# The second weight unit in 512-column pieces between the x tiles, taken by TensorE with k outside

## The edit

Unit 1 is stored and loaded as unit 0 was: in four pieces of 128 x 512, 256 KB each, one behind each of the x tiles 4 to 7. ScalarE and VectorE treat piece k right behind x tile k for all eight k. TensorE takes unit 1 with k outside, waiting for its four pieces one by one. The block of two 1024-column conversions for unit 1 is gone; the squares stand behind the pieces. Counts of waits and the numbers of the units in the weight array follow (`raw_uses`, `high_count`, `low_count`, `wts[u - 2]`). The cut diff:

```diff
-FIRST_PIECES = tuple((i * 512, (i + 1) * 512) for i in range(4))
+FIRST_PIECES = tuple((i // 4, i % 4 * 512, i % 4 * 512 + 512) for i in range(KT))
...
-    return piece + 1 if u == 0 else len(FIRST_PIECES) + len(PIECES) * (u - 1) + piece + 1
+    return 4 * u + piece + 1 if u < 2 else 8 + len(PIECES) * (u - 2) + piece + 1
...
-    return 2 * (u // PARTS + 1) + (2 if u % PARTS == 0 else 0)
+    return 2 * (u // PARTS + 1) + (2 if u % PARTS < 2 else 0)
...
                 eng.dma_start(XT[:, k], xt_in[k]).then_inc(E(f"x_in{k}"), 16)
-                if k < len(FIRST_PIECES):
-                    c0, c1 = FIRST_PIECES[k]
-                    eng.dma_start(raw[:, 0, c0:c1], w0_in[k]).then_inc(E(f"first_in{k}"), 16)
-            unit(1)
+                u, c0, c1 = FIRST_PIECES[k]
+                eng.dma_start(raw[:, u, c0:c1], w0_in[k]).then_inc(E(f"first_in{k}"), 16)
             unit(2)
...
                 act(xgh[:, k], XT[:, k], AF.Copy, scale=PRM(GM + k)).then_inc(E("xh_ready"), 1)
-                if k < len(FIRST_PIECES):
-                    eng.wait_ge(E(f"first_in{k}"), 16)
-                    high_piece(0, *FIRST_PIECES[k])
-                else:
-                    square(k - len(FIRST_PIECES))
-            high(1)
-            for k in range(KT - len(FIRST_PIECES), KT):
+                eng.wait_ge(E(f"first_in{k}"), 16)
+                high_piece(*FIRST_PIECES[k])
+                if k >= 4:
+                    square(k - 4)
+            for k in range(4, KT):
                 square(k)
```

More of the change, by code:

```diff
@@ L104, in raw_uses @@
 def raw_uses(u):
-    return sum(RAW_PLACES[v][0] == RAW_PLACES[u][0] for v in range(1, u + 1))
+    return sum(RAW_PLACES[v][0] == RAW_PLACES[u][0] for v in range(2, u + 1))
 def pool_cols(u):
@@ L366, in unit @@
                     eng.wait_ge(E("v_rows_out"), 16)
-                eng.dma_start(raw_unit(u), wts[u - 1]).then_inc(E(f"raw_in{place}"), 16)
+                eng.dma_start(raw_unit(u), wts[u - 2]).then_inc(E(f"raw_in{place}"), 16)
             eng.dma_start(prm[:], prm_in).then_inc(E("prm_in"), 16)
@@ L858, in _ @@
                 stt(xgl[:, k], XT[:, k], PRM(GM + k), xgh[:, k].bitcast(F32), MUL, SUB).then_inc(E("xl_ready"), 1)
[L859 to L865, removed]
+                eng.wait_ge(E("hi_ready"), k + 1)
+                make_low(eng, *FIRST_PIECES[k]).then_inc(E(f"lo_ready{k // 4}"), 1)
+                if k > 4:
+                    add_square(k - 4)
+            for k in range(4, KT):
                 add_square(k)
@@ L1258, in values @@
                 u = U_V + 2 * hf + part
+                if hf == 0:
+                    h, l = wh[:, u], wl[:, u]
+                    for kk in range(4):
+                        eng.wait_ge(E(f"lo_ready{u}"), kk + 1)
+                        for t in range(4):
+                            o = value_tile(hf, part, t, kk, h, l)
+                            if part == 1 and kk == 3 and t < 3:
+                                o.then_inc(E("mid_unit"), 1)
+                    end_unit(o)
+                    return
                 h, l = unit_in(u)
                 for t in range(4):
-                    if hf == 0 and part == 0:
-                        break
                     if hf == 1 and part == 0 and t == 3:
@@ L1268, in values @@
                         o.then_inc(E("mid_unit"), 1)
[L1269 to L1274, removed]
                 end_unit(o)
@@ L1597 @@
                         g["w_ffn_out"][0])
-    first_unit = np.ascontiguousarray(wts[0].reshape(P, len(FIRST_PIECES), -1).transpose(1, 0, 2))
+    first_units = np.ascontiguousarray(wts[0:2].reshape(2, P, 4, -1).transpose(0, 2, 1, 3).reshape(KT, P, -1))
     gates = np.ascontiguousarray(np.stack([g["lru_w_a"][0], g["lru_w_x"][0]]).transpose(2, 0, 1, 3))
@@ L1621 @@
         maps.append({
-            "wts": wts[1:], "w0": first_unit, "xt": np.ascontiguousarray(_channels(win).transpose(1, 0, 2)),
+            "wts": wts[2:], "w0": first_units, "xt": np.ascontiguousarray(_channels(win).transpose(1, 0, 2)),
             "xo": np.ascontiguousarray(np.concatenate([win[PRE:], win[0:NS]])),
```

## What the kernel has to compute

```python
xn = _rmsnorm(x, n_mix_pre)
proj = xn @ w_in                       # (512 positions, 1024) @ (1024, 8192)
q, fp, iv, og, lx, ly, ga, gb = jnp.split(proj, idx, axis=-1)
...
vh = iv.astype(f32).reshape(B, T, HG_HEADS, HG_DV)
o, S_new = _hgrn2(qh, kk, vh, logf, S0.astype(f32), chunk)
```

## Where the time went without the edit

| | us |
|---|---|
| median of 3 runs | 398.46 (396.93 to 398.57) |
| the profiled execution | 400.63 |
| its span, slowest core (core 4) | 398.8 |
| spans of the eight cores | 393.8 to 398.8 |
| PE busy | 371.3 (93%) |
| VectorE busy | 326.3 (82%) |
| ScalarE busy | 264.9 (66%) |

### Its profile

One profiled execution on the slowest core, in us unless ns is written; L12 is line 12 of the kernel. 1 busy time (PEld: TensorE's weight loads), 2 busy tenths in 40 slices (PEclk: granted clock), 3 DMA queues, 4 the chain that ended last, 5 costly groups with the idle time before them and its releaser, 6 DMA issues.

```text
span 398.8 us, 5033 instructions; the slowest of 8 cores (393.8 to 398.8 us)
## 1 busy us (share of the span) xinstructions
PE 371.3 (93%) x1792; PEld 263.0 (66%) x1792; DVE 326.3 (82%) x498; ACT 264.9 (66%) x368; POOL 81.7 (20%) x106
## 2 busy tenths in 40 slices
PE   1979999999999999998879999699989999999993
PEld 1858888888888888865556658366555656565662
DVE  2789226679989799699799999689979999898983
ACT  4764433485375575277897895867779877778781
POOL 0008101100102002019454253266410000000010
PEclk9989999999999999999998999899998999999999
DMA  7994633203202311379999995999996999999961
GB/s 178 330 310 161 210 107 106 106 2 105 106 2 106 107 21 84 107 198 313 331 335 321 344 329 192 313 316 316 329 339 200 291 317 358 332 339 342 341 282 33
DMA packets 14643, 89.31 MB, mean 224 GB/s; under 512 B 1982, under 2 KB 2366, under 8 KB 4378
## 3 DMA queue, kind: packets, MB, share of 16 engines
q1 hardware_dynamic: 13834, 85.50, 64.2%
q0 software_dynamic: 784, 3.49, 2.7%
HBM read 87.08 MB, written 1.90 MB: 223 GB/s over the span
## 4 chain that ended last, share of the span: by engine, by line
PE 76%; DMA 8%; DVE 6%; ACT 5%; issue 3%; SPq 2%; DVEq 0%; ACTq 0%
PE bank L1367 29%; PE bank L1307 22%; DMA raw<-in_wts 8%; PE gra L1515 8%; PE bank L1252 3%; ACT wh L497 3%; PE gra L1252 3%; PE gix L1252 3%; DVE wl L298 3%; PE gra L1345 2%; PE gix L1345 2%; PE bank L1332 1%; SPq L371 1%; PE gra L1422 1%; ACT conv_mem L676 1%
## 5 line engine op out<-in xcount | busy, mean ns | idle before, releaser
L298 DVE TENSOR_TENSOR wl<-raw,wh 128x1024 fp32r<-128x1024 f32 (+2 forms) x88 | 102.4, 1199 | 28.9 <-ACT wh L497 28.6
L497 ACT ACTIVATE wh<-raw 128x1024 fp32r<-128x1024 f32 (+1 forms) x88 | 86.6, 1031 | 45.4 <-PE bank L1307 22.7
L1367 PE MATMUL bank<-wh,turned 128*66 128x512 f32 x272 | 87.6, 404 | 3.9 <-issue 3.0
L1367 PEld LDWEIGHTS bank<-wh,turned 128*66 128x66 f32 x272 | 37.5, 140 | 29.6 <-issue 6.4
L1367 PE MATMUL bank<-wl,turned 128*66 128x512 f32 x136 | 54.5, 401 | 0.0
L1307 PE MATMUL bank<-xgh,wh 128*128 128x512 f32 x128 | 52.2, 408 | 0.0
L1307 PE MATMUL bank<-xgh,wl 128*128 128x512 f32 x128 | 49.9, 390 | 0.0
L1307 PE MATMUL bank<-xgl,wh 128*128 128x512 f32 x128 | 49.9, 390 | 0.0
L298 DVE TENSOR_TENSOR wl<-xt,wh 128x1024 fp32r<-128x1024 f32 (+1 forms) x32 | 38.3, 1229 | 1.9 <-ACT wh L497 1.7
L497 ACT ACTIVATE wh<-xt 128x1024 fp32r<-128x1024 f32 x32 | 32.1, 1050 | 7.4 <-PE bank L1367 5.9
L1367 PE MATMUL bank<-wh,xoh 128*66 128x512 f32 x80 | 33.2, 415 | 3.4 <-DVE wl L298 3.4
(11 more groups left out here) (242 smaller groups left out, 685.9 us busy)
## 6 DMA issues: line engine op xcount, KB each, us to landing
raw<-in_wts SPq DMA_DIRECT2D x42, 1024.0 KB, 11.1
xt<-in_wts SPq DMA_DIRECT2D x16, 1024.0 KB, 10.9
late<-in_wts SPq DMA_DIRECT2D x10, 1024.0 KB, 11.1
V<-in_wts SPq DMA_DIRECT2D x8, 1024.0 KB, 10.9
xt<-in_xt SPq DMA_DIRECT2D x8, 256.0 KB, 9.4
raw<-in_w SPq DMA_DIRECT2D x4, 256.0 KB, 8.0
gw<-in_gw SPq DMA_DIRECT2D x1, 1024.0 KB, 14.5
gw<-in_shg SPq DMA_DIRECT2D x1, 1024.0 KB, 7.2
```

The lines of the kernel that those rows point to most:

```text
L298: return eng.tensor_tensor(wl[:, u % PARTS, c0:c1], raw_unit(u)[:, c0:c1], wh[:, u % PARTS, c0:c1].bitcast(F32), SUB)
L497: act(wh[:, u % PARTS, c0:c1], raw_unit(u)[:, c0:c1], AF.Copy).then_inc(E("hi_ready"), 1)
L1367: o = mm(bank[0:M], x[:, k], w[:, kk * width:(kk + 1) * width], start=start and kk == 0 and n == 0, stop=stop and kk == 3 and n == 2)
```

## Expected

TensorE, busy for 93% of the span, was taken as the bound, idle 3.08 us before unit 1 on core 4. Core 3's gain of 1.2 us off the median 398.46 gave 397.3, range 395.2 to 399.8.

## Timing with the edit

Change in run time: -0.35%.

| | before | changed |
|---|---|---|
| median of 20 runs, us | 398.38 | 396.86 |
| ratio | | 0.9965 (0.9951 to 0.9979) |
| profiled execution, us | 400.63 | 398.27 |
| span of its slowest core, us | 398.8 | 396.5 |

The account below looks back on a forecast made before the run.

Parts of the forecast that it names:

- The hole and what it costs: Before unit 1: core 4's 3.08 us hole closes; line 1307 starts 34.67 us after unit 0's last matmul.
- The pieces are in time: Unit 1's pieces would be ready before TensorE wants them, with a cover of 3.5 us at first, 4.6 at the end.
- the term for VectorE: VectorE per k, 4 to 7: x tile, weight piece and sum of squares, together 2.13 us against TensorE's 2.72.
- part 1: TensorE takes unit 1 piece by piece; opening (to line 1307's first matmul) gains 4.8 us on core 4, 1.2 core 3.
- What is late next: Unit 2's low part on core 4: ready at 30.9, wanted at 32.8, a cover of 1.9 us.
- The sum: Median run ends with a core like core 3, gaining 1.2 us: 398.46 - 1.2 = 397.3.
- core 4's misfortune: Core 4's 4.8 us opening loss; without it the profiled execution would have ended with core 3, at 399.0.
- One sign that the prediction had set against itself: Last core's middle (line 1307's first matmul to line 1422's) leaving 178 to 182 us would mean the forecast was wrong.
- B: Most runs' last core has a hole as large as core 4's: cut 2.0 to 2.8 us, 396.0; chance 0.30.
- D: Pieces too late, holes of 0.7 to 1 us between them, or unit 2 late: 398.5; chance 0.08.
- C: Cores enter the transfer-bound middle all at once; the latest of a pair pays 2.8 us more: 401.0; chance 0.12.
- The bound of 2.8: Difference between the middles of cores 2 and 3, 181.8 against 179.0, taken as what a pair's latest core might pay again.

Follow-up runs that it names:

- the warm start: 18 matmuls of ones by ones added ahead of unit 0: ratio 0.9923 on the changed kernel, 1.0064 on the kernel before.
- the control's set: Runs including the changed kernel repeated unchanged against the kernel before on the same chip: ratio 0.9973 (0.9955 to 0.9992).
- the last set: Chip 2, against the kernel before: changed kernel with 18 added matmuls, 0.990; with old TensorE order, 1.0002; with one transfer, 0.9999; quarter loads without added matmuls, 0.9853.
- the first set: Chip 13, against the kernel before: changed kernel with old TensorE order, 0.9971, or one transfer, 0.9988; halved loads on changed kernel, 0.994, and kernel before, 0.995.

## Looking back

### Why the prediction came out as it did

Predicted 397.3 (395.2 to 399.8), with a chance of 0.57 that the change stays within 0.5%; measured 396.86, ratio 0.9965. By its steps:

**The hole and what it costs: right.** PE's seam is closed on all eight cores, and the opening lies 34.7 us behind unit 0's last matmul everywhere (core 2: 54.3 - 19.59, core 3: 55.8 - 21.17). No matmul of unit 1 is of the slow kind, where core 4 had seven. Thirteen added matmuls at the same place cost the mean 2.75 of 2.95 us, so the opening passes through.

**The pieces are in time: right, the margin mis-sized.** Piece 7 was done at 20.6 on core 3, well ahead of the 24.2 that the sum gave, and PE wanted it near 29.6: a cover of 9 us, not 4.6. Most of the difference stands at the start: the sum began from core 4, whose piece 3 was the latest of the eight (15.78, the others 13.3 to 14.2), and so put piece 4 at 17.1, where it was done at 14.8 to 16.4. The rest is the term for VectorE, 2.13 us per k as the sum of three durations, where the rows after start 1.9 us apart (their durations in the profile overlap), and four sums of squares counted ahead of piece 7, where only two stand there. For that reason the order of TensorE, in which part 1 saw the gain, was hardly needed: one wait for the whole unit, or one transfer of it, each closes the seam on nearly all cores.

**What is late next: right, mis-sized.** On core 4 unit 2's low part was ready at 28.95 instead of 30.9, as the block for unit 1 no longer waits at 20.2 for its transfer; on the other cores, whose unit 1 had come sooner, it moved by about 1 us at most, to either side. The cover is 4.6 us on core 4, not 1.9, and 2.7 at the least (core 5). That is what left room for the warm start.

**The sum: the mechanism right, its size a little low.** Core 3 was named as the last core, at 396.0; it is the last, at 396.5 (opening 55.8 for 55.9, middle 182.5 for 181.8). The cut of the median was put at 1.2 and is 1.5. The decision that carried it was to read the median run as one without core 4's misfortune. That the number came so close is in part luck: it was taken from one core, and what the eight cores lost at the seam ran from 0 to 4.8 us (0, 0.4, 0, 1.2, 4.8, 1.9, 1.3, 0.9). Their average, 1.3, happens to lie close to core 3's 1.2. Nor is core 3 the last as a rule: in the 17 runs it is so twice. One sign that the prediction had set against itself did come: the middle of the last core is 182.5, outside its 178 to 182.

**The rivals.** B, a large hole in most runs, would have cut 2.0 to 2.8: the two comparisons give 1.5 and 1.4, so it is out. D is out: there are no holes between the pieces, and TensorE does not wait for unit 2. C, slower by contention, did not come, but longer middles as it described them did. The changed kernel's profile has the core of a pair that opens later with the longer middle in all four pairs, by 1.5 to 5.0 us; two of them are core 3 (182.5 against 177.5) and core 1 (180.4 against 178.0). The bound of 2.8 from the profile before was too small. The order of opening is more than chance: in the eleven profiles with full loads the core that opens later has the longer middle in 29 of the 30 pairs whose openings differ by 0.3 us or more. The chains of cores 2 and 3 show how, first core 2, then core 3: the longest transfer in the middle of each, two marks that both pass (line 1016 and line 653), and twelve matmuls of line 1363:

```profile
176.00 10.40 DMA raw<-in_wts
...
198.74 0.60 DVE late L1016
...
210.85 0.57 ACT late L653
...
167.62 19.95 DMA raw<-in_wts
...
203.46 0.61 DVE late L1016
...
205.98 5.25 PE bank L1363 x12
...
212.28 2.94 PE bank L1363 x12
...
217.31 0.57 ACT late L653
```

The stretch from 200 to 236 us of the two, core 2 first (columns as in the earlier trace rows):

```profile
200.00:236.00 36.00, 33.75 (x231) 22.81 (x230) 35.07 (x58) 31.13 (x36) 15.38 (x10) 1.00 0.91 309
...
200.00:236.00 36.00, 32.88 (x200) 20.71 (x199) 33.09 (x59) 30.76 (x37) 15.69 (x11) 0.91 0.94 317
```

Core 3 opens 1.6 us later, is 4.7 behind at the first mark and 6.5 at the second. So about 3.1 us of its excess of 5.0 come by the first mark, where the transfers bound it, and 1.7 between the marks. There TensorE had waited 2.14 us for VectorE, and the twelve matmuls behind that wait run 0.43 us apart and take 5.25 us, the next twelve 2.94; the granted clock of the stretch is 0.91 where core 2 keeps 1.00.

With a quarter of the loads the excess is gone. The timed runs speak for a trade between the two cores of a pair: over the 17 runs of the changed kernel their spans correlate at -0.38, -0.66, -0.76 and -0.86, those of cores that are no pair at -0.01 on average; over 19 of the kernel before in the control's set it is -0.21 to -0.70 and 0.04, over 22 in the last set -0.43 to -0.69 and -0.01. In the first set, whose cores 6 and 7 had the lower clock, there is little of it: -0.02 to -0.35 over 21 runs of the kernel before. In the 17 runs the mean granted clocks of a pair move against each other too (-0.25 to -0.56), so the longer wait and the slow spell behind it seem to come together. By the Trainium skill, page "HBM Reference", section Specifications (TRN2), the two share the bandwidth of one memory domain; the correlations agree with that, but no run here lightens one core of a pair and leaves the other, so sharing as the cause is argued and not shown. What decides which core loses, beside the order of opening, was not tried.

A version that beats both is the changed kernel with the 18 matmuls ahead of unit 0: 0.9923 (0.9909 to 0.9938) and 0.990 (0.9865 to 0.9935) on two chips.

### What to carry to other kernels

Break a wait where it ends, not where it is declared: a unit that is loaded, converted and consumed in pieces needs only its first piece in time, and even one finer stage (loading or consuming) can be enough while the engine behind it is still busy with earlier work. In a kernel whose time is that of the slowest core, compare the same row on all cores before pricing a stall; the largest stall in one profile may be a draw of luck, as core 4's loss of 4.8 us was here, and the median gave back about what the eight cores lost on average. And after a stall is closed, ask what was hidden behind it: here a slow start of TensorE, whose cure cost 0.6% before the change and gave 0.5% after it.

### What the runs showed of the hardware

- TensorE's first matmuls run 0.43 us apart and then 0.227. 0.43 is also the spacing where the granted clock is 0.50, the 1.2 GHz level (core 4 of the kernel before, 26 to 28 us), and 0.227 where it is 1.00, the 2.4 GHz level. At the very start the column reads 1.00 all the same (8 to 12 us, 10 matmuls in 4 us), so a slow start has to be read from the spacing. How many are slow differs between cores and executions of one kernel, from 6 to 14 of unit 0's. The Trainium skill, page "TensorE: Matmul & The Clock Gate", section Part 1: The HAM clock gate, says as much, that the count of cold matmuls varies from run to run; the rows agree. Eighteen matmuls on a tile of ones in the idle time ahead left at most one slow one in unit 0, in all five profiles that have them, but for one core that had a hole of 2.2 us inside unit 0 and eight behind it.
- After a hole the slow kind can come back. In one profile (the kernel before with the warm start) holes of 2.44 and 2.47 us were followed by slow matmuls, holes of 2.51 and 2.96 us were not. In the middle of the changed kernel an idle time of 2.14 us on core 3 was followed by twelve slow ones, one of 2.11 us on core 1 by about six. A faster start can so make a kernel slower, as the kernel before with the warm start shows.
- Of two cores of a pair that stream weights, each at 309 to 323 GB/s (165 to 235 us of the changed kernel), the one that opened later had a middle up to 5.0 us longer, of 177 to 182 us. Over the kernel's 17 runs the sum of a pair's spans varies with a standard deviation of 0.8 to 1.3 us, their difference with 1.6 to 3.0.
